# Expert stages of a two-block network: the full group first in 256 slots, weights at addresses read from memory, one selection of 640 columns

## The chip, the cores and the metric

One core of one Trainium2 chip runs the kernel. The metric is device time in microseconds (us) per execution, the median of several executions. Engines are named as in the profile: PE is TensorE's matmul, PEld its weight load, DVE is VectorE, ACT is ScalarE, POOL is GpSimd, SP is SyncE and SPq the queue of transfers that SP issues.

## The reference, cut to what matters

256 tokens of width 1024 go through a first block (attention, short convolution, two dense feed-forward layers) and a second block of two layers. Each layer of the second block ends in a mixture of experts, and these two stages are what the change touches. All arithmetic is float32.

```python
N_GROUPS = 4; EXPERTS_PER_GROUP = 4; N_EXPERTS = 16
TOP_K_IN_GROUP = 2; D_EXPERT = 256

def hier_moe(x, w_group, b_group, w_router, b_router, w_gate, w_up, w_down):
    ...
    probs_g = jax.nn.softmax((xf @ w_group + b_group).astype(jnp.float32), axis=-1)
    p_top, g_idx = lax.top_k(probs_g, 1)
    ...
    w_top, e_local = lax.top_k(probs_in, TOP_K_IN_GROUP)
    w_top = w_top / jnp.sum(w_top, axis=-1, keepdims=True)
    ids = g_idx * EXPERTS_PER_GROUP + e_local
    gates = jnp.einsum('tk,tke->te', p_top * w_top, jax.nn.one_hot(ids, N_EXPERTS, dtype=jnp.float32))
    h = jax.nn.silu(jnp.einsum('td,edf->tef', xf, w_gate)) * jnp.einsum('td,edf->tef', xf, w_up)
    y = jnp.einsum('tef,efd->td', h * gates[:, :, None].astype(h.dtype), w_down)
    return y.reshape(B, S, D)
```

Every token belongs to one of four groups and uses two of that group's four experts. A group can hold anything from 0 to 256 tokens.

## The kernel before

**Tiles.** The program is written by hand, engine by engine. Every large product is made of three matmuls (`mm3`, lines 1996 to 1998): both operands are split into a high part (ACT copies it to fp32r) and a low part (DVE subtracts), and high by high, high by low and low by high are summed in PSUM.

**Weights.** Weights arrive in units of 128x4x512 float32 (two transfers of 512 KB, lines 423 and 424) in a ring of six raw slots. `split` on ACT (line 644) makes the high part of a unit, `split` on DVE (line 1231) the low part, both into rings of three slots. SP may load a unit into a slot once both splits have read the one that was there. ACT may split a unit once PE has used the one three before it (`unit_used`). `PLAN` numbers the units; `ahead(x)` splits up to unit x+2. An expert has three units: two for gate and up (`gu`), one for down (`dn`).

**An expert stage.** `moe` exists once per engine. After the layer norm and the router, `sort_in` finds each token's group and its rank within it: PE sums the group flags (line 2475), DVE makes `place` (line 1798) and two 128x512 selections with is_equal (line 1801), one column for each of the 4 x 128 slots. PE gathers the token rows into the slots (line 2489: 32 matmuls of 512 columns), ACT takes them out of PSUM with the norm's scale and shift (line 1042) and `window_in` splits a window of 128 slots into high and low (lines 1053 and 1881). DVE meanwhile works out `ranks` and `gates`.

The slots of a group beyond 128 are handled by a fifth window, the overflow: `sel_over` (line 1814) selects those tokens, `over_in` on PE (line 2525) gathers them in float32 from `x_rows`, and `over_base` (line 1824) is the first expert of the overfull group. SP reads it from memory (line 493) when 16 experts' weights have been requested, and fetches the four experts' weights of that group a second time. At most one group can have more than 128 of 256 tokens.

So a stage runs `NTILE` = 20 chunks of 128 slots: 16 experts, then four again for the overflow. On PE a chunk is `turn(c)` (two transposes of the activations), `gate_up(c+1)` (24 matmuls of 512 columns) and `down(c)` (12 of them). ACT does silu, the high part of the activations and the splits; DVE does the product with up and gate value (line 1888), the low part (line 1895) and the splits. After every fourth chunk `y_out` takes the window's result out of PSUM and splits it, and `scatter` (line 2583, 8 matmuls) adds it back to the token rows, using `sel_turned`, the transposed selections, copied once more to fp32r by `turn_in`.

**Around it.** ACT and DVE split the stage's first units ahead of the layer norm and the router. SP walks through the units in order, so the first six units of a stage are loaded as slots come free. POOL applies the layer norm's gain and bias to `x_rows` (lines 611 and 613, four instructions) once the first window is split; the sum at the stage's end needs that.

## Time and profile before

| | us |
|---|---|
| median of 3 runs | 1527.23 (1525.97 to 1529.92) |
| span of the profiled execution | 1531.1 |
| PE busy in it | 1393.8 |
| DVE busy | 1043.8 |
| ACT busy | 763.9 |
| first expert stage, first group flag sums done to last scatter | 946.4 to 1156.4 |
| second expert stage, the same | 1312.0 to 1516.7 |

The page gives no time for the profiled execution other than its span, from first to last instruction. That span is 3.9 us (0.25%) above the median of the timed runs. The two expert stages take 210 and 205 us of it. Rows of the timeline read: start in us, duration in us, engine, line, operation, output and inputs, shape, count, and in brackets how long the engine had been idle and who ended that.

### The profile page before, as it was taken

The page shows a single profiled execution, that of the slowest core. Times are in us where ns is not written, and L with a number is a line of the kernel's source. Part 1 is how long each engine was busy: PE and PEld are TensorE (multiplying, and loading weights), DVE is VectorE, ACT ScalarE, POOL GpSimd, SP SyncE. Part 2 cuts the span into 40 slices and gives each one's busy share as a digit, 9 for nine tenths or more (in the row PEclk, how much of TensorE's full clock was granted, in tenths as well). Part 3 has the DMA queues.
Part 4 walks back from the last instruction along what each step waited for, and adds up shares of the span by engine and source line. Part 5 has one row for each costly group of instructions (what it writes and reads, how often), then busy time and mean ns, then how long its engine had stood idle before and what let it go on. Part 6 is the DMA issues. An engine that isn't in the chain of part 4 may idle for free.

```text
span 1531.1 us, 19757 instructions
## 1 busy us (share of the span) xinstructions
PE 1393.8 (91%) x7546; PEld 1191.3 (78%) x7546; DVE 1043.8 (68%) x1068; ACT 763.9 (50%) x745; POOL 86.0 (6%) x80
## 2 busy tenths in 40 slices
PE   5996999999999899998898689999998978999995
PEld 5975778887899788886898577788877967787884
DVE  7685678877675574454435757888884465788886
ACT  2665344433333434332336326677773484577773
POOL 0010000000100000000000010400003000300000
PEclk9998899999899999999899898999998999799998
DMA  9984559997574375555344212799993621299991
GB/s 359 378 297 143 165 193 302 305 311 261 185 253 140 122 236 192 171 185 165 124 144 145 83 43 83 225 339 352 347 332 111 229 74 56 89 318 346 350 353 55
DMA packets 205898, 327.68 MB, mean 214 GB/s; under 512 B 9520, under 2 KB 140272, under 8 KB 205824
## 3 DMA queue, kind: packets, MB, share of 16 engines
q1 hardware_dynamic: 192528, 276.71, 53.6%
q0 software_dynamic: 13296, 49.93, 9.8%
q8 instruction: 52, 0.85, 0.2%
q14 instruction: 22, 0.18, 0.0%
HBM read 325.56 MB, written 1.05 MB: 213 GB/s over the span
## 4 chain that ended last, share of the span: by engine, by line
PE 74%; DVE 15%; ACT 6%; issue 2%; DMA 2%; SPq 0%; DVEq 0%; ACTq 0%
PE ps L1996 22%; PE ps L1997 21%; PE ps L1998 21%; DVE w_low L1231 4%; ACT w_high L644 2%; PE ps L2489 1%; PE ps L2583 1%; PE ps L2262 1%; PE ps L2176 1%; DMA raw<-in_w_qkv 1%; DVE stats L1727 1%; DVE h_low L1881 1%; DVE scratch L1655 1%; DVE x_rows L1718 1%; PE ps L2189 1%
## 5 line engine op out<-in xcount | busy, mean ns | idle before, releaser
L1231 DVE TENSOR_TENSOR w_low<-raw,w_high 128x2048 fp32r<-128x2048 f32 (+1 forms) x256 | 588.0, 2303 | 311.3 <-ACT w_high L644 309.3
L644 ACT ACTIVATE w_high<-raw 128x2048 fp32r<-128x2048 f32 (+1 forms) x256 | 484.1, 1894 | 373.6 <-PE ps L1998 346.4
L1996 PE MATMUL ps<-w_high,h_high 128*128 128x512 f32 (+1 forms) x928 | 364.4, 393 | 11.4 <-DVE h_low L1387 4.0
L1997 PE MATMUL ps<-w_low,h_high 128*128 128x512 f32 (+1 forms) x928 | 357.9, 386 | 0.0
L1998 PE MATMUL ps<-w_high,h_low 128*128 128x512 f32 (+1 forms) x928 | 357.9, 386 | 0.0
L1996 PEld LDWEIGHTS ps<-w_high,h_high 128*128 128x128 f32 x928 | 176.4, 190 | 46.3 <-issue 7.2
L1998 PEld LDWEIGHTS ps<-w_high,h_low 128*128 128x128 f32 x928 | 176.3, 190 | 35.3
L1997 PEld LDWEIGHTS ps<-w_low,h_high 128*128 128x128 f32 x928 | 176.6, 190 | 32.6 <-issue 0.2
L1996 PE MATMUL ps<-h_high,w_high 128*128 128x256 f32 x624 | 183.3, 294 | 16.2 <-DVE h_low L1324 10.6
L1997 PE MATMUL ps<-h_low,w_high 128*128 128x256 f32 x624 | 181.7, 291 | 0.0
L1998 PE MATMUL ps<-h_high,w_low 128*128 128x256 f32 x624 | 181.5, 291 | 0.0
L1996 PE MATMUL ps<-w_high,act_high 128*128 128x512 f32 x336 | 133.8, 398 | 11.9 <-DVE act_low L1895 6.9
L1996 PEld LDWEIGHTS ps<-h_high,w_high 128*128 128x128 f32 x624 | 125.2, 201 | 18.6 <-issue 14.1
L1998 PE MATMUL ps<-w_high,act_low 128*128 128x512 f32 x336 | 131.7, 392 | 0.0
L1997 PE MATMUL ps<-w_low,act_high 128*128 128x512 f32 x336 | 131.4, 391 | 0.0
L1997 PEld LDWEIGHTS ps<-h_low,w_high 128*128 128x128 f32 x624 | 125.1, 201 | 0.5 <-issue 0.5
L1998 PEld LDWEIGHTS ps<-h_high,w_low 128*128 128x128 f32 x624 | 125.1, 201 | 0.0
L1996 PEld LDWEIGHTS ps<-w_high,act_high 128*128 128x128 f32 x336 | 63.5, 189 | 32.5 <-DVE act_low L1895 13.2
L1998 PEld LDWEIGHTS ps<-w_high,act_low 128*128 128x128 f32 x336 | 63.4, 189 | 13.6
L1997 PEld LDWEIGHTS ps<-w_low,act_high 128*128 128x128 f32 x336 | 63.5, 189 | 12.7
L553 POOL DMA_DIRECT2D scratch<-in_w_ada x40 | 30.3, 757 | 478.0 <-DVE scratch L1277 269.4
L1277 DVE SCALAR_TENSOR_TENSOR features<-scratch,silu_c,features 128x512 f32 x70 | 52.6, 752 | 2.5
(319 smaller groups left out, 1411.1 us busy)
## 6 DMA issues: line engine op xcount, KB each, us to landing
raw<-in_w_down SPq DMA_DIRECT2D x124, 512.0 KB, 4.8
raw<-in_w_gate_up SPq DMA_DIRECT2D x88, 512.0 KB, 5.0
scratch<-in_w_ada POOLq DMA_DIRECT2D x40, 1024.0 KB, 5.6
raw<-in_w_gate SPq DMA_DIRECT2D x80, 512.0 KB, 5.1
raw<-in_w_up SPq DMA_DIRECT2D x80, 512.0 KB, 6.3
raw<-in_w_qkv SPq DMA_DIRECT2D x24, 512.0 KB, 13.0
raw<-in_w_o SPq DMA_DIRECT2D x24, 512.0 KB, 6.3
raw<-in_w_in SPq DMA_DIRECT2D x24, 512.0 KB, 4.9
```

Of the source, the lines that this page charges most:

```text
L553: pool.dma_start(cring[:, q, :, :], v[:, q * UK:(q + 1) * UK, bass.ds(c * NC, NC)]) \
L644: act.activation(wh[u % SPL][:, :, 0:w], raw[u % RAW][:, :, 0:w], ACT.Copy).then_inc(h_split, 1)
L1231: dve.tensor_tensor(wl[u % SPL][:, :, 0:w], raw[u % RAW][:, :, 0:w], wh[u % SPL][:, :, 0:w].bitcast(F32), ALU.subtract).then_inc(l_split, 1)
L1277: i = dve.scalar_tensor_tensor(acc, w, s, acc, ALU.mult, ALU.add)
L1655: dve.copy_predicated(later(scD[:, hs, :].rearrange("p h (c t) -> p (h c) t", c=2), m), mlev[:, l:l + 1, 0:P // 2].rearrange("p a (b m) -> ...
L1718: dve.scalar_tensor_tensor(x2, x2, ALPHA, ps[:, 4 + 2 * t:6 + 2 * t, :], ALU.mult, ALU.add).then_inc(dve_step, 1)
L1727: dve.bn_stats(st[:, 32 + 12 * t + 6 * a:38 + 12 * t + 6 * a], xs[:, t, a * 512:(a + 1) * 512]).then_inc(dve_step, 1)
L1881: dve.tensor_tensor(window_h(hl, w)[:, ks, :], in_windows[:, w, ks, :], window_h(hh, w)[:, ks, :].bitcast(F32), ALU.subtract).then_inc(win ...
L1996: pe.matmul(o, h1, h2, start=start, stop=False, skip_group_check=True)
L1997: pe.matmul(o, h1, l2, start=False, stop=False, skip_group_check=True)
L1998: return pe.matmul(o, l1, h2, start=False, stop=stop, skip_group_check=True)
L2176: i = pe.transpose(ps[:, banks["turned"] + a, y:y + P], prob(w)[:, a, x:x + P], ident[:, :])
```

## The change

**Order and windows.** The group with more than 128 tokens now comes first, in 256 slots (windows 0 and 1); the other three groups get one window each (`NWIN` = 5). If no group is that large, group 0 takes the 256 slots. A stage has 16 chunks: the first four work on 256 slots (gate_up 48 matmuls, down 24, one weight fetch), the other twelve on 128. `NTILE` and the overflow's second fetch are gone: 48 units a stage in place of 60.

**Addresses.** DVE computes `expert_base`, four numbers, from the counts; SP waits for `bases_ready`, reads the four into registers and only then requests the stage's first unit. ACT and DVE therefore split none of the stage's units ahead of the sort (`ahead(PLAN["wo1"] + 1)` for `+ 3`).

**Selection.** One fp32r tensor `sel` of 2 x 640 columns serves the gather, the gate sums and the transposes, in place of two fp32r selections, their float32 copies and `sel_over`. Fourteen small DVE instructions stand ahead of it; the low part of the rows (line 1805 before) goes ahead of them. `keep_busy` after the position sums is 16 matmuls, not 4.

**Gather.** For each k PE makes 4 matmuls of 384 columns (windows 2 to 4) and 4 of 256 (windows 0 and 1). The 256-column part goes through `transposed_mod`'s path straight into `h_high` and `h_low`; ACT interleaves it with the stage's unit splits. `over_in`, `turn_in` and the first `window_in` are gone.

**The rest.** `y_out` and `scatter` of windows 0 and 1 come together after chunk 4. POOL's `apply_rows` waits for `y_low` (both windows' results split) instead of `window_ready`.

```diff
@@ stream_plan
-                        ("mem", 4), ("a_in", 14), ("wo1", 4), ("moe0", 3 * NTILE), ("kv", 8), ("b_in", 4),
-                        ("wo2", 4), ("moe1", 3 * NTILE)):
+                        ("mem", 4), ("a_in", 14), ("wo1", 4), ("moe0", 3 * NEXP), ("kv", 8), ("b_in", 4),
+                        ("wo2", 4), ("moe1", 3 * NEXP)):
@@ SP, moe
-                gu(0, 0)
+                sp.wait_ge(bases_ready, layer + 1)
+                bases = nc.values_load_multi_w_load_instructions(
+                    expert_base[0:1, 0:GRP], engines=[mybir.EngineType.SP], min_val=0, max_val=NEXP - GRP,
+                    bass_reorder=False)[1]
+                expert = [bases[e // GRP] + e % GRP for e in range(NEXP)]
+                gu(expert[0], 0)
                 n[0] += 2
...
+                for e in range(1, NEXP):
+                    gu(expert[e], 0)
+                    dn(expert[e - 1], 2)
                     n[0] += 3
-                dn(base + (GRP - 1), 0)
+                dn(expert[NEXP - 1], 0)
@@ POOL, apply_rows
-                    pool.wait_ge(window_ready, 2 if turns == 7 else GRP + 4)
+                    pool.wait_ge(y_low, 2 if turns == 7 else 8)
@@ ACT, moe
-                    for k in range(KT):
+                    transposed_mod(scale, shift, 0, before=others_in, after=lambda g: ahead(n[0] + 1 - SPL))
+
+                def others_in(g):
+
+                    for k in range(2 * g, 2 * g + 4):
                         act.wait_ge(gathered, gth.up())
-                        act.activation(in_windows[:, 0:GRP, k, :], ps[:, GBANK[k], :].rearrange("p (w s) -> p w s", w=GRP),
+                        act.activation(in_windows[:, 2:NWIN, k, :], ps[:, k % 3, 0:3 * P].rearrange("p (w s) -> p w s", w=3),
                                        ACT.Identity, bias=shift[:, k:k + 1], scale=scale[:, k:k + 1]).then_inc(gather_taken, 1)
...
                     if e == 0:
-                        y_out(w - 1)
+                        act.wait_ge(unit_used, PLAN[ph] + 3 * (c - 1) + 5)
+                        if p == 1:
+                            y_out(0, 2)
+                            y_out(1, 4)
+                        else:
+                            y_out(p, 2)
                     split(2)
@@ DVE, moe
-                ahead(PLAN[ph] - 1)
                 sort_in()
                 ranks()
-                window_in(0, slice(0, UK))
+                mod_pair(0, scale, shift)
+                low(0)
+                low(1)
+                mod_pair(2, scale, shift)
+                ahead(PLAN[ph] - 2)
+                low(2)
+                low(3)
+                ahead(PLAN[ph] - 1)
                 gates()
-                window_in(0, slice(UK, KT))
                 ahead(PLAN[ph])
@@ PE, sort_in
-                    keep_busy(4, 0)
...
+                    keep_busy(16, 0)
+                    pe.wait_ge(rows_low, rlo.up())
+                    pe.wait_ge(sel_ready, sel_n.up(2))
+                    for g in range(4):
+                        for k in (2 * g, 2 * g + 1):
+                            if k >= 3:
+                                pe.wait_ge(gather_taken, gtk.value(k - 2))
...
+                    pe.wait_ge(gather_taken, gtk.up(8))
@@ PE, the loop of a stage
-                for c in range(NTILE):
-                    turn()
-                    if c + 1 < NTILE:
+                for c in range(NEXP):
+                    turn(c)
+                    if c + 1 < NEXP:
                         gate_up(c + 1)
                     down(c)
...
-                    if c == 2:
-                        over_in()
-                    if c and c % GRP == 0:
-                        scatter(c // GRP - 1)
+                    if c == GRP:
+                        scatter(0)
+                        scatter(1)
+                    elif c > GRP and c % GRP == 0:
+                        scatter(c // GRP)
                 scatter(GRP)
```

Where instructions stand. On DVE, between the router's last comparison and the selections, first before, then now (line numbers of the changed kernel; `scratch` holds the routing values, `sel` the new selection, `ps` is PSUM):

```order
L1798 SCALAR_TENSOR_TENSOR scratch<-ps,scratch 128x8 [waits pos_ready,router_ready]
L1801 TENSOR_TENSOR act_high<-ps,scratch 128x512 [waits dve_step]
L1801 TENSOR_TENSOR act_low<-ps,scratch 128x512 [waits sel_ready]
L1805 TENSOR_TENSOR h_low<-x_rows,h_high 128x2048 [waits rows_high,sel_ready]
L1808 COPY scratch<-act_high 128x512 [waits rows_low]
```

```order
L1786 TENSOR_TENSOR h_low<-x_rows,h_high 128x2048 [waits rows_high,router_ready]
L1795 TENSOR_SCALAR scratch<-ps 128x4 [waits pos_ready,rows_low]
...
L1805 TENSOR_REDUCE scratch<-scratch 128x1 [waits dve_step]
L1807 CAST expert_base<-scratch 128x4 [waits dve_step]
L1809 SCALAR_TENSOR_TENSOR scratch<-ps,scratch 128x8 [waits bases_ready]
...
L1822 TENSOR_TENSOR scratch<-scratch 128x2x3 [waits dve_step]
L1825 TENSOR_TENSOR sel<-ps,scratch 128x640 [waits dve_step]
L1825 TENSOR_TENSOR sel<-ps,scratch 128x640 [waits sel_ready]
```

The large subtraction moved ahead of the wait for the positions, and fourteen small instructions now stand between that wait and the first selection.

On ACT, from the exponential's table on, first before, then now (line 644 before and 631 now are the unit splits, 1042 and 1037 take gathered slots out of PSUM, 700 and 704 are `transposed_mod`):

```order
L1039 ACT_TABLE_LOAD [waits exp_ready]
L1042 ACTIVATE features<-ps,cols 128x4x128 [waits gathered] x4
L1053 ACTIVATE h_high<-features 128x4x128 [waits gather_taken]
L1042 ACTIVATE features<-ps,cols 128x4x128 [waits gathered] x4
L1053 ACTIVATE h_high<-features 128x4x128 [waits gather_taken]
L644 ACTIVATE w_high<-raw 128x2048 [waits unit_used,raw_loaded3]
L1059 ACTIVATE small<-ps 128x256 [waits unit_used]
```

```order
L1030 ACT_TABLE_LOAD [waits exp_ready]
L1037 ACTIVATE features<-ps,cols 128x3x128 [waits gathered] x4
L700 ACTIVATE ps<-ps,cols 128x256 [waits xt_ready]
L700 ACTIVATE ps<-ps,cols 128x256 [waits act_step]
L704 ACTIVATE h_high<-ps 128x512 [waits v_ready,act_step]
L704 ACTIVATE h_high<-ps 128x512
L631 ACTIVATE w_high<-raw 128x2048 [waits unit_used,raw_loaded0]
L1037 ACTIVATE features<-ps,cols 128x3x128 [waits gathered] x4
...
L631 ACTIVATE w_high<-raw 128x2048 [waits unit_used,raw_loaded1]
L631 ACTIVATE w_high<-raw 128x2048 [waits unit_used,raw_loaded2]
```

The splits of the stage's units 0, 1 and 2 now stand within and behind the gather; before, the first one behind it was that of unit 3.

On SP, at the end of the attention's output weights, first before, then now:

```order
L424 DMA raw<-in_w_o 128x2x512
L423 DMA raw<-in_w_gate 128x4x256 [waits l_split,h_split]
L424 DMA raw<-in_w_up 128x4x256
L423 DMA raw<-in_w_gate 128x4x256 [waits l_split,h_split]
L424 DMA raw<-in_w_up 128x4x256
```

```order
L423 DMA raw<-in_w_o 128x2x512
L480 TENSOR_LOAD expert_base [waits bases_ready]
L480 ISA x8
L422 ISA [waits l_split,h_split]
L422 DMA raw<-in_w_gate 128x4x256
L423 DMA raw<-in_w_up 128x4x256
```

The load of the bases, and with it the wait for the sort, now stands ahead of all of the stage's weights.

## Rows read from the trace of the kernel before

**Rows 1.** The page, part 1: busy time of each engine over the whole span.

```profile
PE 1393.8 (91%) x7546; PEld 1191.3 (78%) x7546; DVE 1043.8 (68%) x1068; ACT 763.9 (50%) x745; POOL 86.0 (6%) x80
```

**Rows 2.** Windows: stretch, us, busy PE, PEld, DVE, ACT, POOL, clock, DMA share, GB/s.

```profile
1043.95:1080.10 36.15, 35.97 (x162) 29.06 (x161) 32.25 (x24) 27.30 (x24) 0.00 (x0) 1.00 1.02 347
970.00:972.00 2.00, 2.00 (x6) 1.61 (x5) 2.00 (x2) 0.00 (x0) 2.00 (x1) 0.50 1.09 381
```

**Rows 3.** Groups of instructions by form, 1043.95 to 1080.1: busy, mean, idle before.

```profile
L1231 DVE TENSOR_TENSOR w_low<-raw,w_high 128x2048 fp32r<-128x2048 f32 x13 | 29.8, 2288 | 4.2 <-ACT w_high L644 4.2
L644 ACT ACTIVATE w_high<-raw 128x2048 fp32r<-128x2048 f32 x13 | 24.9, 1915 | 5.4 <-PE ps L1998 5.4
```

**Rows 4.** Waits of all engines, then those of SP's queue, 1043.95 to 1080.1.

```profile
PEld ps L1996 <- DVE act_low L1895: 0.9, 2, 0.6
...
SPq L422 <- DVE w_low L1231: 20.2, 12, 3.2
```

**Rows 5.** Timeline of PE in a gate_up, and in the attention's projection.

```profile
1045.42 0.39 PE L1997 MATMUL ps<-w_low,h_high 128*128 128x512 f32 x1
1050.43 0.39 PE L1998 MATMUL ps<-w_high,h_low 128*128 128x512 f32 x1
...
69.82 0.28 PE L1998 MATMUL ps<-h_high,w_low 128*128 128x256 f32 x1
70.90 0.28 PE L1998 MATMUL ps<-h_high,w_low 128*128 128x256 f32 x1
```

**Rows 6.** Timeline of PE at the start of the first expert stage.

```profile
946.35 2.05 PE L2082 MATMUL ps<-ident,ones 128*128 128x128 f32 x8
948.26 0.80 PE L2489 MATMUL ps<-act_high,h_high 128*128 128x512 f32 x1
951.85 0.44 PE L2489 MATMUL ps<-act_high,h_low 128*128 128x512 f32 x1
957.78 0.39 PE L1996 MATMUL ps<-w_high,h_high 128*128 128x512 f32 x1
960.92 2.40 PE L2505 MATMUL ps<-gates,scratch 128*128 128x4 f32 x20 [0.26 <-DVE h_low L1881]
968.33 0.44 PE L2550 MATMUL ps<-ident,small 128*128 128x128 f32 x2 [2.17 <-DVE small L1888]
996.80 3.73 PE L2525 MATMUL ps<-scratch,x_rows 128*128 128x128 f32 x32
```

**Rows 7.** Timeline of DVE, the same stretch.

```profile
947.52 0.69 DVE L1801 TENSOR_TENSOR act_low<-ps,scratch 128x512 fp32r<-128x512 f32 x1
951.89 0.42 DVE L1814 TENSOR_TENSOR scratch<-ps,scratch 128x256 f32<-128x256 f32 x1
952.35 0.16 DVE L1818 TENSOR_SCALAR scratch<-ps 128x4 f32<-128x4 f32 x1
952.54 0.16 DVE L1820 TENSOR_TENSOR scratch<-scratch,group_ids 128x4 f32<-128x4 f32 x1
960.78 6.68 DVE L1231 TENSOR_TENSOR w_low<-raw,w_high 128x2048 fp32r<-128x2048 f32 x2
```

**Rows 8.** Timeline of ACT: the norm ahead of the stage, and the start of it.

```profile
936.73 1.11 ACT L711 ACTIVATE ps<-ps,cols 128x256 f32<-128x256 f32 x2
937.88 1.08 ACT L715 ACTIVATE h_high<-ps 128x512 fp32r<-128x512 f32 x2
942.68 1.91 ACT L1034 ACTIVATE h_high<-x_rows 128x2048 fp32r<-128x2048 f32 x1 [1.92 <-PE ps L2451]
956.62 2.79 ACT L1042 ACTIVATE features<-ps,cols 128x512 f32<-128x512 f32 x4 [0.61 <-PE ps L2489]
```

**Rows 9.** DMA view, 922 to 932, issue group: count, KB, us to landing.

```profile
raw<-in_w_gate SPq DMA_DIRECT2D x2, 512.0 KB, 4.8
```

**Rows 10.** Timeline of POOL at the start of the first expert stage.

```profile
961.10 4.21 POOL L611 TENSOR_TENSOR x_rows<-x_rows,scratch 128x1024 f32<-128x1024 f32 x1 [46.62 <-DVE h_low L1881]
974.18 2.41 POOL L613 TENSOR_TENSOR x_rows<-x_rows,scratch 128x1024 f32<-128x1024 f32 x1
```

More of the change, by code:

```diff
@@ L700, in bank_k, with transposed_mod @@
                 return ps[:, 4 + g, :].rearrange("p (k t) -> p k t", k=2)
-            def transposed_mod(scale, shift, taken):
+            def transposed_mod(scale, shift, taken, before=None, after=None):
                 if taken:
@@ new lines, in sort_in @@
+                done()
+                dve.tensor_reduce(some, full[:, 1:GRP], AX.X, ALU.max).then_inc(dve_step, 1)
+                done()
+                dve.tensor_scalar(full[:, 0:1], some, -1.0, 1.0, ALU.mult, ALU.add).then_inc(dve_step, 1)
+                done()
+                dve.tensor_tensor(scaled, full, first_ids, ALU.mult).then_inc(dve_step, 1)
+                done()
+                dve.tensor_tensor(order, first_ids, scaled, ALU.subtract).then_inc(dve_step, 1)
+                done()
@@ new lines, in sort_in @@
+                dve.tensor_reduce(order[:, 0:1], scaled, AX.X, ALU.max).then_inc(dve_step, 1)
+                done()
+                dve.tensor_copy(expert_base[:, :], order).then_inc(bases_ready, 1)
+                dve.wait_ge(bases_ready, bsr.up())
+                dve.scalar_tensor_tensor(place, by_tile(ps[:, 3, 80:88]), 1.0, group_hot, ALU.add, ALU.mult).then_inc(dve_step, 1)
+                done()
+                dve.tensor_tensor(chosen, place, full.unsqueeze(1).to_broadcast([P, TT, GRP]), ALU.mult).then_inc(dve_step, 1)
@@ new lines, in sort_in @@
+                done()
+                dve.tensor_reduce(where[:, :, 0], chosen, AX.X, ALU.max).then_inc(dve_step, 1)
+                done()
+                dve.tensor_scalar(where[:, :, 1], where[:, :, 0], -float(P), None, ALU.add).then_inc(dve_step, 1)
+                done()
+                dve.tensor_tensor(rest, place, chosen, ALU.subtract).then_inc(dve_step, 1)
+                done()
+                dve.tensor_tensor(moved, rest[:, :, 0:1].to_broadcast([P, TT, GRP - 1]),
+                                  full[:, 1:GRP].unsqueeze(1).to_broadcast([P, TT, GRP - 1]), ALU.mult).then_inc(dve_step, 1)
```

407 lines of the change are left out of this document (189 added, 218 removed).

## The prediction

> **What bounds the kernel now.** Read the page first: PE is busy 91% of the span, DVE 68%, ACT 50% [rows 1]. That is an average, and the change touches only the two expert stages, so the second view is the table of windows for four chunks in the middle of such a stage [rows 2]: PE is busy 35.97 of 36.15 us at full clock, while the DMA engines move 347 GB/s with a share of about 1. Two resources look full. The change takes a fifth of the load from one of them, so the question is which ends last. The waits settle it [rows 4]: in those 36 us SP waited 20.2 us for a low split to free a slot, so the weights are early; ACT waited for PE (5.4 us ahead of its splits) and DVE for ACT [rows 3]; PE's own longest cause is 0.9 us of weight loads behind the activations' low part. PE sets the pace.
>
> PE's price of a matmul is the distance of starts, not the duration. From 1045.42 to 1050.43 there are 22 steps of 512 columns [rows 5]: 0.2277 us each. With 256 columns nine steps take 1.08 us: 0.12 us each. Four chunks are 144 matmuls and 8 of the scatter: 152 x 0.2277 = 34.6 us. The other 1.54 us, 0.39 per chunk, are two transposes (about 0.2) and short waits.
>
> **What is removed from the path: nearly nothing.** The overflow had 4 chunks of 36 matmuls. The first group now has 4 chunks of 72 in place of 36. Both ways a stage has 720 matmuls of 512 columns and 40 of scatter. What goes is 12 units of weights a stage: 12 x 2.29 us of DVE, 12 x 1.92 us of ACT [rows 3] and 12.6 MB of transfers. All of it lies beside PE's work, since each of these waits for PE already; I cost it at nothing. Its cover is PE's own 8.2 us per chunk against 8.06 us of DVE (32.25 / 4).
>
> Really gone from PE are over_in, 3.73 us [rows 6], say 3.6 without its tail, and the fixed part of four chunks, 4 x (0.39 - 0.2), less what four wider turns cost: 0.3 after rounding. Gone elsewhere and hidden: two copies and sel_over on DVE, the copies of turn_in and over_in on ACT.
>
> **What the start of the stage gains in length.** I follow the first stage; 946.35 is the point at which PE has the positions in both kernels.
>
> Selection. The rows' high part ends on ACT at 942.68 + 1.91 = 944.6 [rows 8]. The low part then runs on DVE, as it is now 2.29 us long for 2048 columns, until 946.95. Fourteen small instructions follow at 0.195 us (952.35 to 952.54 [rows 7]): 2.7 us. The two selections have 640 columns: 0.42 us for 256 and 0.69 for 512 give 0.83, with 0.03 between: 1.7 us. Ready at 951.4, where before the second one ended at 948.2. PE meanwhile does 16 busy matmuls. Four of them fit from 946.35 to 948.26, 0.43 each at the low clock; the clock came back at 951.85 before [rows 6] and I let it do so again: 13 calls until then, three at half that price, end at 952.6. So the fill, not the selection, ends last: the gather starts 4.3 us later (3.1 if the selection ended last).
>
> Gather. Before, 32 matmuls from 948.26 to 957.78: 9.5 us, nine of them at the low clock. Now 32 of 384 columns (0.17 by interpolation) and 32 of 256: 9.3 us of PE. But three banks serve the 384-column part, and the eighth of them waits until ACT has taken the fifth. ACT stands there in this order: four takes until 957.1 (0.54 to 0.70 each, from 2.79 / 4 for 512 columns [rows 8]), `transposed_mod` 1.11 + 1.08, then the split of unit 0 until 961.6, then the fifth take, 962.2. PE idles about 2 us. Gather done at 964.1: 11.5 us, +2.0.
>
> First products. gate_up(0) starts at 964.1 and its first half of 24 matmuls ends at 969.6. Unit 1 is split by ACT only after the second pair of norms, 966.4 to 968.3, and by DVE until 970.6: +1.0 of wait. Then 5.5 us, the gate sums (2.4) and the first turn. Before, between 957.78 and the turn at 968.33, 10.55 us held 24 matmuls (5.46) and 5.1 us of sums and waits. Now 2.4 for the sums and 1.4 until DVE, which has the low split of unit 3 and two products of 0.475 to do, is through: 3.8 us, -1.2. After that turn the clock was 0.50 from 970 to 972 [rows 2]. An idle stretch of like length stands there again, so I keep that loss on both sides.
>
> Are the weights there? The bases are ready after the seventh small instruction, 948.3. SP's wait, the load and eight register instructions: I estimate 2 us. A unit landed 4.8 us after its issue when the queue was empty [rows 9]: 955.1, and ACT wants it at 959.7. Cover 4.6 us; the next units follow at about 3 us each (1.05 MB at 347 GB/s) and are wanted at 966.4, 968.3 and 970.2. Nothing else is queued on SP behind that wait. The splits that stood ahead of the norm lay in waiting time of ACT (1.92 us [rows 8]), so their absence there gives nothing.
>
> **What moves to chunk 4.** Two `y_out` stand together after down(3). Counting from its end: ACT copies 1.03 us twice, then splits unit 16 until 4.1; DVE subtracts until 3.6, splits until 6.4, then makes the low part of chunk 4: 6.9. PE wants it at 5.8, after the turn and gate_up(5). And POOL's four instructions, that ran at the stage's start, begin there. Beside them a low split took 3.34 us, not 2.29 (6.68 for two [rows 7]), and POOL's own 4.21 against 2.41 alone [rows 10]. That makes PE's wait 1.1 to 2.2 us. The 16 matmuls of scatter behind down(4), 3.6 us, let DVE catch up, so it is paid once; a single y_out costs 0.45 now, 0.9 for two waits [rows 4]. I take +1.1 net, between 0 and 2.2.
>
> The rows have DVE and POOL both slower by a part. The Trainium skill, SBUF — State Buffer (SBUF: two separate sides), says the port pair they share is an exclusive lock, held for the whole instruction. By that each split would wait out a POOL instruction of 2.4 us, the stall would be near 3.5 us instead of 2.2, and the sum of two stages 2.6 us above what its upper end is here.
>
> **Sum for a stage:** 4.3 + 2.0 + 1.0 - 1.2 - 3.6 - 0.3 + 1.1 = +3.3 to 3.4 us. The second stage has the same order and the same lengths to within 0.2 us. Two stages: +6.8 us. The sum is made on a profiled execution with a span of 1531.1 us; it is a difference, so I add it to the median of the runs, 1527.2: **1534.0 us**.
>
> **Rivals.**
> *The start is better than my chain (no change).* If the clock stays up after the first turn (as the first half of gate_up had full clock after 0.3 us of waiting), 1.65 us come back per stage; if y_out is covered, 1.1. Stage: +0.6, time 1528.5. For it: the idle stretch is 1.4 us against 2.17. Against: the sums of 4 columns, which keep PE nearly empty, stand right ahead of it.
> By the Trainium skill, TensorE: Matmul & The Clock Gate (What's actually happening), the array falls to 1.2 GHz once PE was idle and returns after activity; by that both readings stay open, and a further fall after the 2 us in the gather would add up to 0.4 us net.
> *The freed engines speed PE (faster).* With fill hidden (-1.2), no wait for unit 1 (-1.0), a shorter ACT chain (-0.5), the clock up (-1.65), no stall at chunk 4 (-1.1), a stage is 2.1 us shorter than before; if matmuls also run at 0.2267 in the 288 of the wide phase, 0.3 more. Time 1522.4. It needs all of them at once.
> *The weights come late (much slower).* If SP takes longer over the four bases and their addresses, or transfers begin slowly, each us beyond the 4.6 of cover moves the whole stage. A first unit 4 us too late gives +7.4 per stage, 1542. For it: the trace has no start of a stage from an empty ring behind a register load. Against: six units can be requested at once.
> *The change doesn't save what it says.* The order lists show 48 units a stage; 25 MB less must be seen. It would change nothing in the time, which is why I give it no chance of its own.
>
> **How the numbers follow.** Forecast near 1534: 0.46. No change: 0.30. Faster: 0.12. Late weights or a POOL stall of several us: 0.12. 0.3% of 1527.2 is 4.6 us, about what a measurement of this kernel can tell from no change. Faster by more than that 0.12, within it 0.30, slower 0.58. The forecast alone spans 1532 to 1538. For 8 in 10 I take the no-change case down to 1526 and half of the late case, up to 1541.
>
> **What the profile after would show.** The steady chunks should keep 9.04 us; the wide ones about 17 us with DVE and ACT half idle. DMA bytes should fall by 25 MB. The first gate_up should begin 17.7 us after the position sums (11.4 before), with ACT's first unit split standing between the fourth and fifth take and no wait of ACT for a transfer. A wait of ACT for `raw` there means late weights. PE's wait at down(4) shows the price of POOL. I am wrong if wide chunks take clearly less than 2 x 8.2 us, which would mean that something other than PE set the pace.

## The result, and the profile after

| | before | after |
|---|---|---|
| median of the runs, us | 1528.58 (1525.97 to 1530.97, 4 runs) | 1540.39 (1537.15 to 1545.52, 4 runs) |
| ratio | 1 | 1.0075, 95% interval 1.0053 to 1.0097 |
| profiled run: span, us | 1531.1 | 1537.9 |
| first expert stage, us | 213.50 | 219.25 |
| second expert stage, us | 208.12 | 213.42 |
| between the stages, us | 152.16 | 151.81 |

The changed kernel is slower by 11.5 us (0.0075 x 1528.6), where +6.8 us was forecast. A stage is counted here from VectorE's first instruction on the router's sums to its first instruction of the norm behind the stage. Four rows of the changed kernel's VectorE timeline give the two lengths:

```profile
938.86 0.20 DVE L1766 TENSOR_TENSOR scratch<-ps,scratch 128x40 f32<-128x40 f32 x1 [3.59 <-PE ps L2471]
1158.11 1.22 DVE L1708 SCALAR_TENSOR_TENSOR x_rows<-x_rows,ps 128x1024 f32<-128x1024 f32 x1 [0.83 <-PE ps L2602]
...
1309.92 0.20 DVE L1766 TENSOR_TENSOR scratch<-ps,scratch 128x40 f32<-128x40 f32 x1 [4.60 <-PE ps L2471]
1523.34 1.22 DVE L1708 SCALAR_TENSOR_TENSOR x_rows<-x_rows,ps 128x1024 f32<-128x1024 f32 x1 [0.83 <-PE ps L2602]
```

The stages are longer by 5.75 and 5.30 us, 11.05 together, about as much as the runs differ by. The spans differ by less (6.8 us) since the stretch ahead of the first stage, the same program in both but for the unit splits that moved, was 3.8 us longer in the profiled execution of before.

Part 1 of the page of after, and the groups of splits [rows 1, 3]:

```profile
PE 1394.7 (91%) x7594; PEld 1198.2 (78%) x7594; DVE 1002.3 (65%) x1056; ACT 714.3 (46%) x705; POOL 86.2 (6%) x80
...
L1217 DVE TENSOR_TENSOR w_low<-raw,w_high 128x2048 fp32r<-128x2048 f32 x232 | 539.8, 2332 | 330.2 <-ACT w_high L631 328.0
L631 ACT ACTIVATE w_high<-raw 128x2048 fp32r<-128x2048 f32 x232 | 438.0, 1892 | 391.2 <-PE ps L2018 364.1
```

The change does what it says: 24 splits fewer, 41 us less work on DVE and 50 us less on ACT, 302.54 MB moved in place of 327.68. PE's busy time is where it was (1393.8 before), and PE sets the pace. One number here hints at the finding: the mean of a split is 2332 ns over the whole span (2303 in before), where one takes 2288 in an undisturbed stretch.

Windows of after, with the columns of [rows 2]: four steady chunks, the two stretches at low clock, and two wide chunks:

```profile
1073.80:1109.94 36.14, 35.96 (x162) 29.07 (x161) 32.26 (x24) 26.99 (x22) 0.00 (x0) 1.00 1.06 362
975.90:980.50 4.60, 4.60 (x13) 3.63 (x12) 1.96 (x2) 0.60 (x1) 0.00 (x0) 0.50 1.07 362
1049.40:1052.50 3.10, 3.10 (x7) 2.48 (x8) 3.10 (x1) 0.00 (x0) 3.02 (x2) 0.51 0.63 242
990.00:1024.40 34.40, 34.40 (x161) 28.64 (x161) 17.81 (x13) 15.53 (x14) 0.00 (x0) 1.00 0.55 184
```

The steady chunks are as before, 36.14 against 36.15 us [rows 2]. The two wide chunks of the last row take 17.2 us each, with DVE and ACT half idle and the DMA share at 0.55. PE at the start of the first stage [rows 6]:

```profile
942.53 5.76 PE L2102 MATMUL ps<-ident,ones 128*128 128x128 f32 x32
948.05 0.60 PE L2507 MATMUL ps<-sel,h_high 128*128 128x384 f32 x2
...
957.67 0.62 PE L2507 MATMUL ps<-sel,h_high 128*128 128x384 f32 x2 [1.64 <-ACT features L1037]
966.03 0.50 PE L2016 MATMUL ps<-w_high,h_high 128*128 128x512 f32 x1 [0.67 <-DVE w_low L1217]
971.65 2.29 PE L2525 MATMUL ps<-scratch,sel 128*128 128x4 f32 x20
975.12 1.12 PE L2567 MATMUL ps<-ident,small 128*128 128x128 f32 x4 [1.18 <-DVE small L1894]
```

And PE, DVE and POOL (three answers, one fence each) where the second phase begins, in chunk 4:

```profile
1040.61 0.38 PE L2567 MATMUL ps<-ident,small 128*128 128x128 f32 x2
...
1049.40 0.80 PE L2016 MATMUL ps<-w_high,act_high 128*128 128x512 f32 x1 [2.94 <-DVE act_low L1906]
1049.99 0.63 PE L2017 MATMUL ps<-w_low,act_high 128*128 128x512 f32 x1
```

```profile
1041.87 2.35 DVE L1913 TENSOR_TENSOR h_low<-ps,h_high 128x1024 fp32r<-128x1024 f32 x2 [1.99 <-ACT h_high L1082]
1044.59 4.42 DVE L1217 TENSOR_TENSOR w_low<-raw,w_high 128x2048 fp32r<-128x2048 f32 x1 [0.36 <-ACT w_high L631]
1048.93 0.41 DVE L1906 TENSOR_TENSOR act_low<-ps,act_high 128x256 fp32r<-128x256 f32 x1
1049.27 4.12 DVE L1217 TENSOR_TENSOR w_low<-raw,w_high 128x2048 fp32r<-128x2048 f32 x1
1053.30 0.47 DVE L1894 SCALAR_TENSOR_TENSOR small<-small,scratch,ps 128x256 f32<-128x256 f32 x1
1053.69 8.51 DVE L1217 TENSOR_TENSOR w_low<-raw,w_high 128x2048 fp32r<-128x2048 f32 x2
```

```profile
1044.46 2.39 POOL L598 TENSOR_TENSOR x_rows<-x_rows,scratch 128x1024 f32<-128x1024 f32 x1 [135.03 <-DVE h_low L1913]
1046.93 4.30 POOL L600 TENSOR_TENSOR x_rows<-x_rows,scratch 128x1024 f32<-128x1024 f32 x1
1051.31 4.34 POOL L598 TENSOR_TENSOR x_rows<-x_rows,scratch 128x1024 f32<-128x1024 f32 x1
```

Read the three together. `y_low` lets POOL go at 1044.46, 0.13 us ahead of DVE's next split. That split takes 4.42 us, of which its own work is 2.29; it ends 2.1 us later than it could, and the low part of the activations stands behind it. PE waits 2.94 us, and its matmuls then start 0.43 us apart and not 0.23 for 3.1 us: the clock is 0.51. The second stage has the same wait of 2.94 us at the same place.

### The profile page after: what moved, and what is told of

It reads as the page before. It is cut to its first block, busy times and chain, and to the rows that moved or that the text cites. A ratio compares the mean times of both kernels' runs of the same rounds, so it can differ in the third digit from the quotient of the medians.

```text
span 1537.9 us, 19565 instructions
## 1 busy us (share of the span) xinstructions
PE 1394.7 (91%) x7594; PEld 1198.2 (78%) x7594; DVE 1002.3 (65%) x1056; ACT 714.3 (46%) x705; POOL 86.2 (6%) x80
## 2 busy tenths in 40 slices
DMA packets 186701, 302.54 MB, mean 197 GB/s; under 512 B 8752, under 2 KB 123120, under 8 KB 186624
## 4 chain that ended last, share of the span: by engine, by line
PE 74%; DVE 14%; ACT 7%; issue 2%; DMA 2%; SPq 0%; POOL 0%; DVEq 0%; ACTq 0%
PE ps L2016 21%; PE ps L2018 21%; PE ps L2017 21%; DVE w_low L1217 4%; ACT w_high L631 3%; PE ps L2102 1%; PE ps L2602 1%; PE ps L2282 1%; PE ps L2196 1%; DMA raw<-in_w_qkv 1%; DVE stats L1717 1%; DVE ps L1320 1%; DVE scratch L1645 1%; DVE x_rows L1708 1%; PE ps L2209 1%
## 5 line engine op out<-in xcount | busy, mean ns | idle before, releaser
L1217 DVE TENSOR_TENSOR w_low<-raw,w_high 128x2048 fp32r<-128x2048 f32 x232 | 539.8, 2332 | 330.2 <-ACT w_high L631 328.0
L631 ACT ACTIVATE w_high<-raw 128x2048 fp32r<-128x2048 f32 x232 | 438.0, 1892 | 391.2 <-PE ps L2018 364.1
L2016 PE MATMUL ps<-w_high,h_high 128*128 128x512 f32 (+1 forms) x864 | 337.4, 391 | 13.3 <-DVE h_low L1377 4.2
L2018 PE MATMUL ps<-w_high,h_low 128*128 128x512 f32 (+1 forms) x864 | 331.7, 384 | 0.0
L2017 PE MATMUL ps<-w_low,h_high 128*128 128x512 f32 (+1 forms) x864 | 331.5, 384 | 0.0
L2016 PEld LDWEIGHTS ps<-w_high,h_high 128*128 128x128 f32 x864 | 163.8, 190 | 47.3 <-issue 7.2
L2018 PEld LDWEIGHTS ps<-w_high,h_low 128*128 128x128 f32 x864 | 163.5, 189 | 32.4
L2017 PEld LDWEIGHTS ps<-w_low,h_high 128*128 128x128 f32 x864 | 163.9, 190 | 30.4 <-issue 0.2
L2102 PE MATMUL ps<-ident,ones 128*128 128x128 f32 x436 | 60.8, 305 | 0.0
L2102 PEld LDWEIGHTS ps<-ident,ones 128*128 128x128 f32 x436 | 59.8, 221 | 1.0 <-issue 0.5
```

The costliest lines, as they stand in the source:

```text
L631: act.activation(wh[u % SPL][:, :, 0:w], raw[u % RAW][:, :, 0:w], ACT.Copy).then_inc(h_split, 1)
L1217: dve.tensor_tensor(wl[u % SPL][:, :, 0:w], raw[u % RAW][:, :, 0:w], wh[u % SPL][:, :, 0:w].bitcast(F32), ALU.subtract).then_inc(l_split, 1)
L2016: pe.matmul(o, h1, h2, start=start, stop=False, skip_group_check=True)
L2017: pe.matmul(o, h1, l2, start=False, stop=False, skip_group_check=True)
L2018: return pe.matmul(o, l1, h2, start=False, stop=stop, skip_group_check=True)
L2102: pe.matmul(ps[:, bank, 0:P], ones[:, :], ident[:, :], start=True, stop=True)
```

## Experiments

Each was timed 6 to 12 times in five rounds beside the kernel before on the same chip; the row of after is the result above. "Stages" are the two lengths as defined above, from the profiled execution. No program was profiled twice, and the profiled execution is not always a typical one: it took 1529.5 us with constant addresses, 1530.0 for before with its fill and 1521.4 for DVE's whole split, where the medians are 1524.4, 1524.2 and 1524.4. Versions that are one program up to the second turn differ there by up to 2.9 us a stage, nearly all of it in how long the clock stays low behind the first turn (from turn(0) to turn(1) pass 17.3 to 20.1 us). So a difference of 1 or 2 us between two stage lengths says little by itself, and the text below goes by single stretches.

| kernel | median, us | ratio to before, 95% interval | stages, us |
|---|---|---|---|
| after | 1540.39 | 1.0075 (1.0053 to 1.0097) | 219.25, 213.42 |
| POOL in chunk 2 | 1537.19 | 1.0047 (1.0027 to 1.0066) | 213.65, 211.20 |
| second y out later | 1538.67 | 1.0062 (1.0040 to 1.0084) | 218.81, 213.68 |
| both edits | 1533.00 | 1.0025 (1.0011 to 1.0040) | 214.10, 210.22 |
| fill ahead of down(4) | 1540.64 | 1.0077 (1.0051 to 1.0102) | 217.75, 213.14 |
| both, constant addresses | 1524.35 | 0.9969 (0.9947 to 0.9991) | 209.14, 207.10 |
| both, addresses behind selections | 1530.26 | 1.0009 (0.9993 to 1.0026) | 213.74, 208.20 |
| both, fill ahead of first turn | 1529.58 | 1.0001 (0.9984 to 1.0018) | 211.73, 209.07 |
| both and the last two | 1530.45 | 1.0008 (0.9991 to 1.0026) | 212.82, 208.14 |
| the same, DVE's high part, 8 and 5 fills | 1532.78 | 1.0019 (1.0002 to 1.0035) | 214.96, 208.91 |
| both, fill, DVE's high part | 1529.95 | 1.0004 (0.9987 to 1.0020) | 212.26, 209.57 |
| both, fill, DVE's whole split | 1524.35 | 0.9972 (0.9956 to 0.9987) | 211.96, 205.48 |
| before, fill ahead of first turn | 1524.21 | 0.9978 (0.9963 to 0.9993) | 211.96, 206.63 |

### What makes the stall in chunk 4

Theory A: POOL's instructions and DVE's splits exclude each other. Rival B: the two `y_out` that stand ahead of the split. The first edit moves POOL alone:

```diff
-                    pool.wait_ge(y_low, 2 if turns == 7 else 8)
+                    pool.wait_ge(window_ready, 1 if turns == 7 else 4)
```

> GpSimd's adding of norm gain and bias to the rows (four instructions) is let go by the third tile's input in chunk 2 and not by the two tiles' y out in chunk 4, so it runs while the chunks are 17.2 us long. Theory A (the stall ahead of down(4) is VectorE kept waiting by GpSimd's instructions): the split and the low part ahead of down(4) take 2.29 and 0.4 us again, PE's wait falls from 2.94 to about 1.0 us and TensorE keeps its clock: 1.9 + 1.3 us less in each stage, about 1534. The splits that now lie beside GpSimd in the wide chunks take 4 us and cost nothing. Theory B (the two y outs ahead of the split make the stall): the wait stays near 2.9 us, about 1540.

The second puts the second tile's `y_out` behind the next low part, on ACT and DVE alike (DVE's code is shown), and moves PE's wait for it to the scatter:

```diff
                     low_part(c <= GRP)
+                    if c == GRP + 1:
+                        y_out(1, 4)
                     split()
...
-                    if e == 0 and p == 1:
-                        y_out(0, 2)
-                        y_out(1, 4)
-                    elif e == 0:
-                        y_out(p, 2)
+                    if e == 0:
+                        y_out(0 if p == 1 else p, 2)
                     split(2)
...
-                        pe.wait_ge(y_low, ylo.up(2 if p == 1 else 1))
+                        pe.wait_ge(y_low, ylo.up())
...
                         pe.wait_ge(turns_taken, ttk.up())
+                        pe.wait_ge(y_low, ylo.up())
```

> The second tile's y out is put behind the split and the next act low part; down(4) waits for the first tile's alone, the scatter for the second's. GpSimd is let go by the second one, so it starts later too. Both theories: act low is there when gate_up(5) ends, the wait of 2.94 us and the low clock behind it are gone, 4.2 us in each stage, about 1532. Theory A adds that GpSimd still stretches three or four splits, now behind down(4): if one of them is late for a product or for a unit's first matmul, 1 to 3 us a stage come back (1534 to 1538).

> Both edits at once. Theory A and B alike: no wait ahead of down(4), no split stretched in chunks 4 and 5, 4.2 us less in each stage, about 1532. Beside the two single edits it tells how much of the stall each takes: by A the first edit alone takes three quarters of it, by B nothing.

With POOL moved, PE's row at the same place reads:

```profile
1048.29 0.50 PE L2016 MATMUL ps<-w_high,act_high 128*128 128x512 f32 x1 [0.81 <-DVE act_low L1906]
```

The wait is 0.81 us, not 2.94 (0.82 in the second stage), the clock stays up, and from turn(4) to turn(7) pass 30.46 us in place of 33.99. This is A's number; B had the wait at 2.9. The median is 4.3 us lower by the ratios, against 6.4 expected, and the two intervals overlap, so it is the stretch in the trace that carries the finding. (The first stage is shorter by more, 5.6 us, but 2.6 of them are a clock that did not fall behind the first turn.) POOL's four instructions now lie in the wide phase, beside one split of 4.34 us and one of 2.88, and DVE has room for them there.

With the second `y_out` later, the wait is gone as both theories said, but only 0.7 us of the 33.99 are saved: 33.26 remain. DVE's and PE's rows of that kernel show where it came back:

```profile
1051.25 8.52 DVE L1215 TENSOR_TENSOR w_low<-raw,w_high 128x2048 fp32r<-128x2048 f32 x2
1059.70 0.41 DVE L1904 TENSOR_TENSOR act_low<-ps,act_high 128x256 fp32r<-128x256 f32 x1
1060.03 4.15 DVE L1215 TENSOR_TENSOR w_low<-raw,w_high 128x2048 fp32r<-128x2048 f32 x1
```

```profile
1064.63 0.44 PE L2564 MATMUL ps<-ident,small 128*128 128x128 f32 x2 [1.46 <-DVE small L1892]
1068.65 0.50 PE L2013 MATMUL ps<-w_high,third_high 128*128 128x512 f32 x1 [0.82 <-DVE w_low L1215]
1072.32 0.50 PE L2013 MATMUL ps<-w_high,act_high 128*128 128x512 f32 x1 [0.66 <-DVE act_low L1904]
```

POOL starts later there, and it is the splits of chunks 5 and 6 that wait for it: 2.94 us of PE's time in three smaller waits. The queue that POOL leaves on DVE was moved, not removed. That was A's addition to the expectation, and it was larger than expected: of 4.2 us, 3.5 came back and not 1 to 3, and the median is 1538.7, not 1534 to 1538. With both edits the stretch is 29.52 us: 4.5 less than after, of which POOL alone takes 3.5 and the order of the y outs 0.9 more. The median, 1533.0, is 7.6 us below after's by the ratios (8.4 expected).

Of the 2.94 us and the low clock behind it, which counts? The next kernel fills the wait:

```diff
                     first, last = e == 0, e == GRP - 1
+                    if c == GRP:
+                        keep_busy(16, 6)
```

> The changed kernel with 16 matmuls of nothing (2.9 us, into a free bank) ahead of down(4), which is as long as PE waits there. If the clock that falls to 0.50 behind the wait costs 1.3 us, as the pitch of its matmuls says, that is saved in each stage: 1537.8. If the wait alone counts, 1540.4; if the wait was shorter in most executions, above that.

The clock did stay up; its window over down(4) reads 1.00 where after has 0.51:

```profile
1050.00:1054.00 4.00, 4.00 (x23) 3.44 (x23) 4.00 (x2) 0.27 (x1) 3.92 (x2) 1.00 0.69 236
```

And yet nothing was saved (1540.6). The fill itself took 3.5 us and not 2.9, some 0.4 longer than the low part needed. turn(5) came 15.63 us after turn(4) and not 16.69, but chunk 5 then took 9.27 us and not 8.41, since PE ran into the splits that POOL held back (two of them 8.51 us long, as in after). The low clock cost nothing here, since another engine was what PE caught up with.

### What the start of a stage costs

The address from memory, taken out:

```diff
-                sp.wait_ge(bases_ready, layer + 1)
-                bases = nc.values_load_multi_w_load_instructions(
...
-                expert = [bases[e // GRP] + e % GRP for e in range(NEXP)]
+                expert = list(range(NEXP))
...
-            ahead(PLAN["wo1"] + 1)
+            ahead(PLAN["wo1"] + 3)
```

> The version with both edits (GpSimd in chunk 2, the second y out later; 1533.0 us), and in it SyncE's addresses are constants, with no wait for the selection, and ScalarE's and VectorE's splits of the first units lie ahead of the sort again; the experts come in their fixed order, so the weights are not those of the sorted groups. Theory: the address from memory costs the start of each stage the wait of 1.64 us in the gather (ScalarE's split between its takes) and the 0.67 us for the second unit: 2.3 us less in each stage, about 1528.5. Rival: those waits only stand in for others (VectorE has two splits more ahead of the router's sums, or the takes bind the gather anyway), and it stays at 1532 to 1533; then the start's price is the selection and the gather alone.

Both waits are gone, and the first turn comes 33.26 and 33.67 us after the router's sums, not 36.92 and 36.60. That is 3.3 us a stage on average, 2.3 of them the two waits; the stages are 5.0 and 3.1 us shorter, the runs 8.6 us by the ratios (the intervals leave 5 to 12). Of the first stage's 5.0, 0.7 are a gather that started earlier behind the same fill and 1.4 a clock that did not fall behind the first turn, and both vary among versions that are one program there. Without them the two stages are 2.9 and 3.0 us shorter, which is what the traces show for the address and the order of the splits that hangs on it; chunk 4 costs more, the 4.5 us above. This kernel takes the experts in their fixed order, so it leaves out what the addresses are for. With addresses known at the start the change would be faster than the kernel before, 0.9969.

> The version with both edits, and the four instructions that make the experts' addresses lie behind the two selections, with 12 matmuls of the filling kind and not 16. The gather starts 0.8 us earlier by four times 0.20 us, the weights' first DMA 2.4 us later. If the raw weights are there in time for ScalarE's split between its takes, 0.7 us less in each stage (1531.6); if not, ScalarE waits there for up to 2.4 us and the gather with it, 1.6 us more in each (1536).

```diff
                     dve.wait_ge(sel_ready, sel_n.up())
+                dve.tensor_tensor(scaled, full, first_ids, ALU.mult).then_inc(dve_step, 1)
...
+                dve.tensor_copy(expert_base[:, :], order).then_inc(bases_ready, 1)
...
-                    keep_busy(16, 0)
+                    keep_busy(12, 0)
```

The selection was ready 7.99 us after the router's sums and not 8.79, and the gather started at 8.79 in both stages, so the fill of 12 still ended last. The waits in the gather (1.65 us) and ahead of unit 1 (0.68) did not grow, so the weights, whose first DMA left 3.1 us later (expected 2.4), were still not what was late. But they were there only just in time: the first unit's second half landed 16.26 us behind the router's sums (issue at 11.11, 5.2 to landing), and ACT split the unit from 16.28 on. The runs are 2.4 us below "both edits" by the ratios, at overlapping intervals.

> The version with both edits and six matmuls of nothing ahead of the first turn, 1.1 us, as long as PE waits there. If the stretch at clock 0.50 behind the first turn (3 to 5 us in each stage) comes from that wait, it is gone: 1.5 to 2 us less in each stage, 1529 to 1530, unless a split then is late instead, as with the filled wait ahead of down(4), and gives it back. If the clock falls for what PE did before (the gate sums of 2.3 us), it falls all the same: 1533.

```diff
                     two = c < GRP
+                    if c == 0:
+                        keep_busy(6, 6)
```

> The kernel before, with 11 matmuls of nothing (2.0 us) ahead of the first turn of each stage, where PE waits 2.17 us and the clock then falls to 0.50 for about 3.5 us. If the fill keeps the clock, 1.5 us less in each stage, about 1525.5, and the same edit's gain in the changed kernel says nothing for the change. If it falls all the same, 1528.5.

The last is the same edit with 11 matmuls in the kernel before. The changed kernel gained 3.7 us by the ratios, the kernel before 3.4 (0.9978). Windows over the stretch behind the first turn, both stages; first of "both edits", then with the fill, then of before with its fill:

```profile
977.00:982.00 5.00, 4.38 (x15) 3.70 (x16) 3.37 (x4) 0.60 (x1) 0.00 (x0) 0.66 1.10 359
1343.00:1348.00 5.00, 4.81 (x14) 3.94 (x15) 2.94 (x3) 0.60 (x1) 0.00 (x0) 0.50 1.02 335
```

```profile
981.00:986.00 5.00, 5.00 (x25) 4.13 (x24) 2.33 (x2) 0.60 (x1) 0.00 (x0) 1.00 1.06 345
1345.00:1350.00 5.00, 5.00 (x23) 4.33 (x22) 2.48 (x2) 0.60 (x1) 0.00 (x0) 0.77 1.08 348
```

```profile
968.00:973.00 5.00, 5.00 (x25) 4.19 (x24) 3.74 (x2) 2.13 (x2) 4.92 (x2) 1.00 0.69 218
1332.00:1337.00 5.00, 5.00 (x29) 4.31 (x28) 4.27 (x4) 2.09 (x3) 4.92 (x2) 1.00 0.76 231
```

In the changed kernel the low stretch is gone in one stage and stays in the other, where the clock fell while the fill ran: its 6 matmuls took 2.2 us there, 1.4 in the first stage. So the wait is not the whole of the reason; the gate sums of 4 columns stand ahead of it in both. Nor does the clock always fall behind the unfilled wait of 1.18 us: of the fourteen stages of versions without this fill, twelve take 18.6 to 20.1 us from turn(0) to turn(1) and two take 17.3 (the first stages of "POOL in chunk 2" and of "constant addresses"). Of the ten stages with the fill, the runs below included, eight take 17.3 and two 17.6 and 18.1. In the kernel before the low stretch is gone in both. The gain belongs to neither kernel and says nothing for the change.

> All four edits at once, the addresses behind the selections and the fill ahead of the first turn among them: 4.2 us less than the changed kernel in each stage by the first two, 0.7 and 1.5 to 2 by the others, about 1528, the time of the kernel before; at 1533 the two last do nothing.

1530.45 us: the two last edits don't add up. In the second stage the gather's wait was 2.05 us, 0.3 of it because ACT waited for the first unit's weights, which the later addresses had delayed, and the clock fell behind that wait.

### A split that stands in ACT's way

In the gather PE waits 1.64 us since ACT splits unit 0 between its takes. The next kernel gives that high part to DVE, which is idle there, and the one after it moves the low part too:

```diff
                 mod_pair(0, scale, shift)
+                high_here()
                 low(0)
...
+                dve.tensor_copy(wh[u % SPL][:, :, :], raw[u % RAW][:, :, :]).then_inc(h_split, 1)
```

> The version with both edits and the fill ahead of the first turn (1529.6 us), and in it VectorE takes the high part of the first unit, in its idle 2.7 us between the two pairs of taken columns, so that ScalarE's takes follow each other. If the raw weights have landed by then, the gather's wait of 1.63 us goes: 1.6 less in each stage, about 1526.5. Rival: they land only after 954, VectorE stands in the queue for them, the low parts of the tiles behind it are late, and the first gate_up starts no earlier or later: 1529.6 to 1533. If that is so, what the address from memory costs is the arrival of the weights and not ScalarE's order.

DVE's rows, then the only wait of PE from there to the first turn:

```profile
953.93 1.23 DVE L1230 CAST w_high<-raw 128x2048 fp32r<-128x2048 f32 x1
956.30 1.29 DVE L1321 TENSOR_TENSOR h_low<-ps,h_high 128x512 fp32r<-128x512 f32 x2 [1.14 <-ACT h_high L710]
957.51 1.13 DVE L1331 TENSOR_SCALAR ps<-ps,cols 128x256 f32<-128x256 f32 x2
958.67 2.29 DVE L1221 TENSOR_TENSOR w_low<-raw,w_high 128x2048 fp32r<-128x2048 f32 x1
```

```profile
961.07 0.47 PE L2027 MATMUL ps<-w_high,h_high 128*128 128x512 f32 x1 [1.77 <-issue]
```

The gather has no wait any more, the first gate_up has 1.77 us (and a low clock of some 3 us behind it, in both stages), and the time is 1530. But the rival's reason fails: the weights were there, since DVE's copy began without a wait. They were there by little: the unit's second half landed 13.10 us behind the router's sums, and the copy began at 13.35. What PE waited for is the low part, which ends at 960.96.

The next is the same with other numbers: the addresses behind the selections as above, and two fills shorter.

```diff
-                    keep_busy(16, 0)
+                    keep_busy(8, 0)
...
-                        keep_busy(6, 6)
+                        keep_busy(5, 6)
```

> The same, with the addresses' four instructions behind the selections and 8 matmuls ahead of the gather and not 16, 5 ahead of the first turn. The selection is ready 8.0 us after the router's sums and not 8.8, and the fill, which with 12 still ended 0.5 to 0.8 us behind it, is over before that: the gather starts at 8.1, where it started at 8.9 to 9.9: 1.2 less in each stage than e_dve_high's, about 1524, if the raw weights (0.8 us later) are not what it then waits for; otherwise as e_dve_high, or 1 us a stage worse.

1532.8 us, where about 1524 was expected. The gather began at 8.14 us in both stages, as meant. DVE's row for the high part, then the window over the gather's first 5 us:

```profile
957.66 1.23 DVE L1230 CAST w_high<-raw 128x2048 fp32r<-128x2048 f32 x1 [2.61 <-DMA raw<-in_w_up]
```

```profile
949.00:954.00 5.00, 4.46 (x19) 4.50 (x20) 3.93 (x21) 1.34 (x2) 0.00 (x0) 0.58 0.13 21
```

The condition that the expectation named did not hold: the first DMA leaves 3.1 us later than in the version before, and DVE waits 2.61 us for the weights (2.24 in the second stage). The unit's low part then ends at 963.46. PE, whose gather was over at 960.94, waits 2.62 us and starts the first gate_up at 963.56 (1.77 us of wait with the earlier addresses). The gather did run at a mean clock of 0.58 in its first 5 us, where after has 1.00; but PE waited behind it for the weights, so no run here shows what the shorter fill costs by itself.

Back at the kernel with DVE's high part, the low part moves up:

```diff
                 high_here()
+                ahead(PLAN[ph] - 2)
                 low(0)
                 low(1)
                 mod_pair(2, scale, shift)
-                ahead(PLAN[ph] - 2)
```

> As the version in which VectorE takes the high part of the first unit (1530 us), with the unit's low part right behind it and not behind the two tiles' first low parts. There the weights had landed when VectorE asked for them (no wait ahead of the high part), and the first gate_up waited 1.77 us for the low part, which ended 4.7 us behind the high one. If VectorE's order is what holds the start, that wait goes, the second unit becomes late by up to 0.9 us, and the start is 0.9 to 1.8 us shorter in each stage: 1526.5 to 1528. If the low parts of the tiles, now 2.3 us later, are wanted first, nothing is gained: 1530.

1524.35 us, 0.9972 (0.9956 to 0.9987): the wait at the first gate_up is gone, 0.89 us stand ahead of unit 1 as expected, and there is no low clock behind the first turn in either stage. That is below the 1526.5 to 1528 expected. It is the only version with the change's function that beats the kernel before, by 4.3 us; the kernel before with its fill stands at 0.9978, and the two can't be told apart.

## Why the prediction was right in its direction and too small in its sum

The direction and the place were right, the sum too small: +3.4 us a stage against 5.3 to 5.8. The time of 1540.4 us still lies within the range of 1526 to 1541, but just within it, and in part by luck: the upper end was half of the case in which the weights come late, and they did not. In the first stage, term by term:

| term, us | predicted | measured |
|---|---|---|
| position sums to start of the gather | +4.3 | 1.91 to 5.52: +3.6 |
| gather | +2.0 | 11.6 long: +2.1 |
| wait for unit 1 | +1.0 | +0.67 |
| gate sums and wait before the first turn | -1.2 | 15.48 - 10.93 - 0.67 = 3.88 for 5.1: -1.2 |
| over_in | -3.6 | in before, turn(2) to turn(3) 12.45, turn(1) to turn(2) 8.42: -4.0 |
| fixed parts | -0.3 | what is left of 5.75: -0.8 |
| low clock behind the first turn | 0 (the same on both sides) | turn(0) to turn(1) over its length with the fill: 19.91 - 17.25 = 2.66 for 11.16 - 9.51 = 1.65: +1.0 |
| chunk 4 | +1.1 (0 to 2.2) | turn(4) to turn(7) 33.99 for 27.77 and 1.82 more of scatter: +4.4 |

The 10.93 us are the 48 matmuls of gate_up(0) at 0.2277 us. The 1.82 us are the eight matmuls of scatter that the changed kernel has in that stretch and before has not. In the second stage chunk 4 measures +4.7 in the same way. The experiments agree: with both edits the stretch is 29.52 us, the 27.77 and 1.82 of the kernel before. The smaller misses of the first stage (-0.7 at the gather's start, +0.1 in the gather, -0.3 for the second unit, -0.4 for over_in, -0.5 for the fixed parts, +1.0 of low clock) add up to -0.8.

**The failed step** is the double y_out at chunk 4, priced at +1.1 us. It was priced from one row, "6.68 for two" [rows 7], which was halved to 3.34 us for a split beside POOL. That row is a merged one. The second of its two splits by itself reads, in the trace of the kernel before:

```profile
962.98 4.48 DVE L1231 TENSOR_TENSOR w_low<-raw,w_high 128x2048 fp32r<-128x2048 f32 x1
```

POOL started at 961.10 and took 4.21 us [rows 10]; the first split, at 960.78, had already begun and took its 2.29 us; the second took 4.48. The profile after shows splits one by one, at 4.42 and 4.12 us, and POOL's at 4.30 to 4.34 where alone it takes 2.39. A half of 6.68 was the mean of one split that paid nothing and one that paid everything. Four such splits follow each other, so DVE is about 8 us late in all, and the scatter of 3.6 us, which was to let it catch up, doesn't.

The Trainium skill, SBUF — State Buffer (SBUF: two separate sides), has the shared port pair of VectorE and GpSimd as an exclusive lock, held for the whole instruction, and taken by a VectorE instruction with two inputs in SBUF when it stands against a GpSimd instruction that reads SBUF. The prediction set this against the row and kept to the row. The trace agrees with the page: 4.42 us is 2.29 plus about one POOL instruction of 2.4, and the activations' low part, which reads PSUM, kept its 0.41 us amid them. By that reading the prediction had a stall near 3.5 us, which makes 3.4 - 1.1 + 3.5 = 5.8 us a stage and 1538.8 us. That this meets the measured length is partly chance: chunk 4 is 4.4 to 4.7 us, and the smaller misses make up for the rest.

**What held.** The steady chunks kept 9.04 us, the wide ones took 17.2, and 12 units fewer a stage gave PE nothing. Transfers fell by 25 MB. The first gate_up began 17.1 us after the position sums (17.7 forecast), with ACT's split of unit 0 between the fourth and fifth take. SP's first DMA came 1.8 us after the bases (2 estimated), and ACT waited for no transfer: the first unit landed 2.9 and 3.9 us before ACT split it, where 4.6 of cover was forecast. The fill ended last, as forecast, but only 0.4 us behind the selection and not 1.2: the term of the gather's start is 0.7 us smaller for it.

**The rivals.** The late weights did not come about. Freed engines sped nothing up. The better start was half right: the losses at the first turn can mostly be taken away (3.7 us for both stages), but in the kernel before as well. A POOL stall of several us was named in one case with the late weights, at 0.12 together, as though it were an accident; it is a plain consequence of two rows.

## What to carry to other kernels

Read a row that stands for two instructions as two, by their starts and by those of the other engine, before an average of it is used as a price: an exclusive resource shows up as one instruction that pays nothing and one that pays double. Where an event is moved, look at what it lets go on another engine (here `y_low` let GpSimd go in the busiest place of VectorE), and put that work where VectorE is half idle: one changed wait was worth 3.5 us of the first stage's trace. A repair that only moves the waiting instruction away moves the queue along with it, and filling a wait to keep the clock up pays only if no other engine is late behind it. Where a version misses, look first whether the condition that its expectation named held: here the weights of the first unit had 0.25 us to spare, and in two of the versions that request them 3.1 us later an engine waited for them.

## What was not expected of the hardware

- Only the low splits, whose two inputs both lie in SBUF, grew beside GpSimd (from 2.29 to as much as 4.5 us, less where GpSimd's instruction was nearly over). Instructions of VectorE that read PSUM kept their 0.41 and 0.47 us between the stretched ones.
- VectorE copies 128x2048 from f32 to fp32r in 1.23 us, where ScalarE takes 1.91 and VectorE's own subtraction of that size 2.29.
- Sixteen matmuls of fill took 3.5 us at full clock ahead of down(4) and 5.2 to 6.2 ahead of the gather, where the clock comes back somewhere within them; that moved the gather's start between 8.93 and 9.87 us after the router's sums, for versions that are one and the same program up to there.
- With eight matmuls fewer ahead of the gather its first 5 us ran at a mean clock of 0.58, and behind a wait of 1.18 us ahead of the first turn the clock stayed up in two stages of fourteen.
